# Silu through Tanh, and inverse square roots as a power on GpSimd, in a two-layer hybrid encoder on eight cores

## The chip, the cores and the metric

One Trainium2 chip, eight cores, each on one sequence of the batch and with no traffic between cores. A core has five engines that run their own queues strictly in order and wait for each other by semaphores: TensorE (PE), VectorE (DVE), ScalarE (ACT), GpSimd (POOL) and SyncE (SP). DMAs are issued from SP's and POOL's queues. The metric is the device time of the slowest core, in microseconds (us). About 2% is what a measurement of this kernel can tell from no change.

## What is computed

Two layers of x <- x + W_out . concat[SSD, differential attention, neighbourhood attention](W_in . RMSNorm(x)) on x of 2048 x 1024. Only the norms and the gates matter here:

```python
def _rmsnorm(x, w):
    y = xf * lax.rsqrt(jnp.mean(xf * xf, axis=-1, keepdims=True) + EPS)
    return y * w
...
    hdn = _rmsnorm(x, norm_w[i])                      # 1024 wide
...
    q = _rope(_rmsnorm(q, qk_norm_w[0]), cos, sin) * (d ** -0.5)   # 64 wide, q and k, both attentions
    o = _rmsnorm(o, subln_w) * (1.0 - lam_init)       # 128 wide
    return o * jax.nn.silu(g)                         # both attentions
...
    xbc = jax.nn.silu(_dwconv_centred(xbc, conv_w, conv_b))
    y = (y_f + y_b + D * xs) * jax.nn.silu(z)
    yg = yg * lax.rsqrt(jnp.mean(yg * yg, axis=-1, keepdims=True) + EPS)   # 512 wide
```

## The kernel before

Sixteen token tiles of 128 rows. All engine work goes through a small program class that records operations in program order, adds semaphore waits from declared reads and writes, and hands each engine its operations in that order; nothing is reordered, so an operation that waits holds up everything behind it on its engine. PSUM banks are exclusive: whoever reads one also blocks its next writer.

The inverse root of a norm is written as three ScalarE operations: Square (with an accumulator, or with a sum on DVE), Ln with scale 1/n and bias EPS, Exp with scale -0.5. The gates use the Silu function of ScalarE. The build puts a table load in front of an activation whose function is not in the loaded table.

The stages of a layer, in order:

- **phase_hdn** (layer 0 only): per tile Square, Ln, Exp on ACT, a scale on DVE (`STT(hb[b], xb, s1, nwb)`), eight PE transposes, an ACT copy. Just ahead of it, `pf_qkvg` issues four weight loads of w_in from POOL's queue; each waits for the landing of the one before.
- **prep_qkvg**, once for the differential ("diff") and once for the neighbourhood ("na") attention. Per tile PE makes four PSUM banks q, k, v, g in a rotation of seven; DVE copies q and k out; ACT copies v out. `chain(tt, i)` for q and then k: ACT Square, DVE sum to 128x8 (`RED`), ACT Ln and Exp, DVE multiply by the inverse root; with rope (diff) two half-width POOL multiplies, then two DVE operations; without (na) one DVE multiply. After every odd tile ACT runs Silu on two g banks, the previous tile's and its own. The first of these two banks is the v bank of the next tile, so PE's v matmuls, then the ACT copy of v, and behind it in ACT's queue the Square of the next q chain, wait for it. Transposes of the previous tile follow.
- **diff attention**: 256 iterations of S matmuls, an ACT Exp of 128x1024, and O matmuls; every 16 iterations a block ends. fin_stage1 (DVE) runs at once; fin_stage2 (four Squares, Ln, Exp on ACT) two iterations later; fin_stage3 (DVE scale and gate, PE transposes) two more later. Weight loads for the next stage stand at the start of POOL's queue here.
- **na attention**: Exp on ACT, table multiply on DVE; no norm, no Silu.
- **phase_ssd**: softplus and decays, then for each of two groups a convolution (whose Silu stays as it is), a state pass, and a main loop of 16 iterations. `iteration(cn, cc_)` prepares chunk cn and finishes chunk cc_ = cn - 1. On DVE in order: two `Gm` multiplies, the 128x2048 subtract `Dd`, `ya`, `yb`, `yy`, two 128x1024 `Mt` multiplies (which need ACT's Exp of Dd), and `yo` (which needs the inverse root). On POOL: three `Xt` multiplies, `ya+yb`, `yy*sz`. On ACT: Relu and Exp of 128x2048, Silu of z from PSUM bank 3, Square of yy, Ln, Exp, a copy for the chunk before. PE's z matmuls of the next chunk wait until bank 3 has been read.
- **phase_out**: per tile 32 matmuls, two DVE adds, a store; in layer 0 also the next layer's RMSNorm, as in phase_hdn, inside the same loop.

Of the kernel before, what the change touches and what calls it, by code (L numbers as in the profile page):

```python
# [486 lines left out]
def qk_norm_rope(c, src_ps, t_src, sq, t_sq, ss8, t_ss8, tbuf, t_tb, ubuf, t_ub, TC, TS_, t_tab, tt, dst, t_dst, rope):  # L487
    P = c.P
    P.op("act", ACT(sq, src_ps, AF.Square), reads=[t_src], writes=[t_sq])
    P.op("dve", RED(ss8, sq.rearrange("p (g d) -> p g d", d=64)), reads=[t_sq], writes=[t_ss8])  # L490
    P.op("act", ACT(ss8, ss8, AF.Ln, scale=1.0 / 64, bias=c.epsc), reads=[t_ss8, c.t_eps], writes=[t_ss8])
    P.op("act", ACT(ss8, ss8, AF.Exp, scale=-0.5), reads=[t_ss8], writes=[t_ss8])
    t3 = tbuf.rearrange("p (g d) -> p g d", d=64)
    P.op("dve", TT(t3, src_ps.rearrange("p (g d) -> p g d", d=64), bc(ss8.unsqueeze(2), [128, 8, 64]), ALU.mult),
         reads=[t_src, t_ss8], writes=[t_tb])
    if rope:
        u3 = ubuf.rearrange("p (g d) -> p g d", d=64)
        P.op("pool", TT(u3[:, :, 0:32], t3[:, :, 32:64], bc(TS_[:, tt, 0:32].unsqueeze(1), [128, 8, 32]), ALU.mult),
             reads=[t_tb, t_tab], writes=[t_ub])
        P.op("pool", TT(u3[:, :, 32:64], t3[:, :, 0:32], bc(TS_[:, tt, 32:64].unsqueeze(1), [128, 8, 32]), ALU.mult),  # L500
             reads=[t_tb, t_tab], writes=[t_ub])
        P.op("dve", TT(t3, t3, bc(TC[:, tt, :].unsqueeze(1), [128, 8, 64]), ALU.mult), reads=[t_tb, t_tab], writes=[t_tb])
        P.op("dve", TT(dst, tbuf, ubuf, ALU.add), reads=[t_tb, t_ub], writes=[t_dst])
    else:
        P.op("dve", TT(dst.rearrange("p (g d) -> p g d", d=64), t3, bc(TC.unsqueeze(1), [128, 8, 64]), ALU.mult),
             reads=[t_tb, t_tab], writes=[t_dst])
# [890 lines left out]
```

How the kernel before makes its waits and increments, by code:

```python
        def emit_stream(s, engobj):  # L159
            known = {}
            for o in streams[s]:
                waits = {}
                cand = list(need[o.idx])
                if o.isdma and o.prev_same_sem is not None:
                    cand.append(o.prev_same_sem)
                for p in cand:
                    k = p.semid
                    if known.get(k, 0) >= p.semval:
                        continue
                    if waits.get(k, (0, None))[0] < p.semval:
                        waits[k] = (p.semval, p)
                for k, (v, p) in waits.items():
                    engobj.wait_ge(sem_of(p), v)
                    known[k] = v
                    self.n_waits += 1
                ins = o.fn(engobj)
                if o.isdma:
                    ins.then_inc(dsems[o.semid[0]][o.semid[1]], 16)
                elif o.sig:
                    ins.then_inc(esem[o.semid], 1)
            if s == "sp":
                for o in final_waits:
                    engobj.wait_ge(sem_of(o), o.semval)
```

## Time and profile before

| what | value |
|---|---|
| two runs | 4368.13 and 4422.06 us, median 4395.1 us |
| span of the profiled execution, slowest core | 4355.3 us (cores 4331.3 to 4355.3) |
| PE busy | 2461.6 us, 57% |
| DVE busy | 1860.6 us, 43% |
| ACT busy | 1961.8 us, 45% |
| POOL busy | 715.2 us, 16% |
| mean granted clock by core | 0.742 to 0.746 |

Which of the two runs the profile belongs to is not recorded; its span is 12.8 us under the lower one and 66.8 us under the higher. No engine is busy for more than 57% of the span, so waits, not one engine's work, set the time. In the rows, "start us, us" are the start and the duration, x2 a run of two, and the bracket is the idle time before and who ended it.

### The profile page before, as it was taken

What the parts mean: (1) busy time and instruction counts of PE and PEld (TensorE: products, weight loads), DVE (VectorE), ACT (ScalarE), POOL (GpSimd) and SP (SyncE); (2) the same over time, 40 slices, a digit from 0 to 9 for tenths busy, and PEclk for the clock granted to TensorE, in tenths of its full rate; (3) what the DMA queues carried; (4) which work ended last, traced back from release to release, by engine and by line L of the source; (5) the groups of instructions that cost most, each with busy time, mean ns of one, the idle gap of its engine ahead of it and who ended that gap; (6) DMA issues with size and microseconds to landing.
All of it is one profiled execution on the core that took longest, in us unless ns stands there. A gap on an engine that the chain in (4) does not pass through costs nothing.

```text
span 4355.3 us, 54863 instructions; the slowest of 8 cores (4331.3 to 4355.3 us)
## 1 busy us (share of the span) xinstructions
PE 2461.6 (57%) x16848; PEld 1306.8 (30%) x16848; DVE 1860.6 (43%) x3555; ACT 1961.8 (45%) x2885; POOL 715.2 (16%) x656
## 2 busy tenths in 40 slices
PE   1665556675557347443654656555856583464439
PEld 1223333333444114111222223333334351232214
DVE  1453332365622663563113532333656316635641
ACT  3235556444423564463111346564444334654640
POOL 0120000000001551552001210000000005524530
PEclk9887888795558568666887877887965586686669
DMA  5002000004111342244322020000031113422345
...
DMA packets 185128, 244.91 MB, mean 56 GB/s; under 512 B 70268, under 2 KB 150140, under 8 KB 182792
## 3 DMA queue, kind: packets, MB, share of 16 engines
...
## 4 chain that ended last, share of the span: by engine, by line
PE 29%; ACT 23%; DVE 18%; issue 17%; DMA 7%; POOL 4%; DVEq 1%; ACTq 1%; SPq 0%; POOLq 0%
PE psall L233 19%; ACT arena L209 19%; DVE arena L213 9%; PE psall L232 8%; POOL arena L213 4%; ACT L209 4%; DVE arena L227 3%; DVE arena L223 2%; DMA arena<-na_tab 2%; DVE arena L245 2%; PE psall L237 2%; DVE arena L249 2%; DMA arena<-x 1%; DMA arena<-w_in 1%; DVE arena L218 1%
## 5 line engine op out<-in xcount | busy, mean ns | idle before, releaser
L233 PE MATMUL psall<-arena 128*128 128x512 bf16 (+3 forms) x8280 | 1838.0, 387 | 1052.0 <-ACT arena L209 558.9
L209 ACT ACTIVATE arena<-arena 128x8 f32<-128x8 f32 (+9 forms) x1232 | 740.3, 606 | 1420.6 <-DVE arena L213 635.1
L233 PEld LDWEIGHTS psall<-arena 128*128 128x128 bf16 (+1 forms) x8280 | 739.4, 112 | 1923.7 <-issue 1480.8
L209 ACT ACTIVATE arena<-psall 128x1024 bf16<-128x1024 f32 (+6 forms) x1196 | 941.8, 808 | 737.2 <-PE psall L233 454.1
L213 DVE TENSOR_TENSOR arena<-arena 128x512 f32<-128x512 f32 (+7 forms) x1192 | 905.2, 760 | 695.2 <-ACT arena L209 396.9
L232 PE MATMUL psall<-arena 128*128 128x129 bf16 (+4 forms) x7232 | 583.9, 235 | 421.8 <-ACT arena L209 352.8
L213 POOL TENSOR_TENSOR arena<-arena 128x512 bf16<-128x512 f32 (+2 forms) x568 | 660.9, 1175 | 865.5 <-DVE arena L213 803.2
L232 PEld LDWEIGHTS psall<-arena 128*128 128x128 bf16 (+1 forms) x7232 | 470.4, 111 | 632.4 <-issue 628.5
L213 DVE TENSOR_TENSOR arena<-psall,arena 128x512 f32<-128x512 f32 (+1 forms) x466 | 264.1, 578 | 705.3 <-PE psall L233 316.0
L227 DVE COPY arena<-psall 128x512 bf16<-128x512 bf16 (+3 forms) x386 | 199.5, 542 | 510.8 <-PE psall L232 438.3
L237 PE MATMUL psall<-arena 128*128 128x128 bf16 (+1 forms) x1336 | 148.8, 261 | 415.6 <-DVE arena L223 190.3
L223 DVE SCALAR_TENSOR_TENSOR arena<-arena 128x128 f32<-128x128 f32 (+3 forms) x354 | 192.0, 542 | 351.6 <-ACT arena L209 327.4
L209 ACT ACT_TABLE_LOAD x201 | 257.9, 1283 | 83.8 <-DVE arena L245 24.2
L241 POOL DMA_DIRECT2D arena<-w_in x46 | 40.7, 886 | 1426.1 <-issue 744.8
L237 PEld LDWEIGHTS psall<-arena 128*128 128x128 bf16 (+1 forms) x1336 | 108.3, 117 | 487.7 <-issue 469.0
L253 POOL MEMSET arena<- 128x2 bf16 (+4 forms) x30 | 7.6, 269 | 1198.0 <-issue 512.6
L245 DVE TENSOR_REDUCE arena<-arena 128x8 f32<-128x512 f32 (+1 forms) x130 | 88.0, 677 | 65.9 <-ACT arena L209 65.7
L213 DVE TENSOR_TENSOR arena<-arena,psall 128x512 f32<-128x512 f32 x120 | 82.7, 689 | 21.8 <-PE psall L233 16.0
L223 DVE SCALAR_TENSOR_TENSOR arena<-psall,arena 128x64 bf16<-128x64 f32 x256 | 72.6, 284 | 27.4 <-DVE arena L249 0.9
L218 DVE TENSOR_SCALAR arena<-arena 128x128 f32<-128x128 f32 (+1 forms) x138 | 38.5, 280 | 81.1 <-DMA arena<-diff_qk_norm 53.9
L249 DVE RECIPROCAL arena<-arena 128x1 f32<-128x1 f32 x256 | 42.0, 164 | 27.6 <-DVE arena L249 0.8
L209 ACT ACTIVATION_READ_ACCUMULATOR arena<-arena 128x1 f32 x224 | 42.5, 190 | 0.0
...
## 6 DMA issues: line engine op xcount, KB each, us to landing
...
arena<-x SPq DMA_DIRECT2D x48, 512.0 KB, 5.2
...
yT<-arena SPq DMA_DIRECT2D x128, 128.0 KB, 1.9
...
sf_d<-arena SPq DMA_DIRECT2D x64, 128.0 KB, 1.7
```

The source lines that it names most:

```text
L209: return lambda e: e.activation(out=out, in_=in_, func=func, **kw)
L213: return lambda e: e.tensor_tensor(out=out, in0=in0, in1=in1, op=op)
L218: return lambda e: e.tensor_scalar(out=out, in0=in0, scalar1=s1, scalar2=None, op0=op0)
L223: return lambda e: e.scalar_tensor_tensor(out=out, in0=in0, scalar=scalar, in1=in1, op0=op0, op1=op1)
L227: return lambda e: e.tensor_copy(out=out, in_=in_)
L232: return lambda e: e.matmul(out, lhsT, rhs, start=start, stop=stop, skip_group_check=True)
L233: return lambda e: e.matmul(out, lhsT, rhs, start=start, stop=stop)
L237: return lambda e: e.transpose(out, in_, ident)
L241: return lambda e: e.dma_start(out=out, in_=in_)
L245: return lambda e: e.tensor_reduce(out=out, in_=in_, axis=AX.X, op=(op or ALU.add))
L249: return lambda e: e.reciprocal(out=out, in_=in_)
L253: return lambda e: e.memset(ap, v)
```

## The change

Where ScalarE computed Ln and Exp for an inverse root, DVE now adds n*EPS to the sum of squares (`RSQ`) and POOL raises the result to the power -0.5 (`POW`, a tensor_tensor against a constant tile of -0.5). The factor sqrt(n) is folded into the weight tiles, once per stage. Silu(g) becomes (tanh(g/2) + 1) * g: Tanh on ACT into an SBUF tile, then one DVE operation that reads that tile and the PSUM bank; the factor one half is folded into weights or the ones column of V. The Silu of the convolution and the softplus are as before. The tiles gth and zth for the tanh have one buffer each.

```diff
+def RSQ(out, in_, add):
+    return lambda e: e.tensor_scalar(out=out, in0=in_, scalar1=add, scalar2=None, op0=ALU.add)
+def POW(out, in_, ex):
+    return lambda e: e.tensor_tensor(out=out, in0=in_, in1=ex, op=ALU.pow)
...
+    c.mhalf = A.alloc([128, 8], F32)
+    P.op("pool", MEMSET(c.mhalf, -0.5), writes=[c.t_eps])
...
+    P.op("dve", TS(nwb, nwb, 32.0, ALU.mult), reads=[t_nwb], writes=[t_nwb])
...
-        P.op("act", ACT(s1, s1, AF.Ln, scale=1.0 / DM, bias=c.epsc), reads=[t_ss[tt], c.t_eps], writes=[t_ss[tt]])
-        P.op("act", ACT(s1, s1, AF.Exp, scale=-0.5), reads=[t_ss[tt]], writes=[t_ss[tt]])
+        P.op("dve", RSQ(s1, s1, DM * EPS), reads=[t_ss[tt]], writes=[t_ss[tt]])
+        P.op("pool", POW(s1, s1, c.mhalf[:, 0:1]), reads=[c.t_eps, t_ss[tt]], writes=[t_ss[tt]])
...
-        P.op("act", ACT(s8, s8, AF.Ln, scale=1.0 / 64, bias=c.epsc), reads=[t_s8, c.t_eps], writes=[t_s8])
-        P.op("act", ACT(s8, s8, AF.Exp, scale=-0.5), reads=[t_s8], writes=[t_s8])
+        P.op("dve", RSQ(s8, s8, 64 * EPS), reads=[t_s8], writes=[t_s8])
+        P.op("pool", POW(s8, s8, c.mhalf[:, 0:8]), reads=[c.t_eps, t_s8], writes=[t_s8])
...
-                    P.op("act", ACT(G[:, t2, :], ps[gbank[t2]], AF.Silu), reads=[tps[gbank[t2]]], writes=[t_G[t2]])
+                    P.op("act", ACT(gth, ps[gbank[t2]], AF.Tanh, scale=0.5), reads=[tps[gbank[t2]]], writes=[t_gth])
+                    P.op("dve", STT(G[:, t2, :], gth, 1.0, ps[gbank[t2]], ALU.add, ALU.mult), reads=[t_gth, tps[gbank[t2]]], writes=[t_G[t2]])
...
-        P.op("act", ACT(r3, r3, AF.Ln, scale=1.0 / 128, bias=c.epsc), reads=[t_r, c.t_eps], writes=[t_r])
-        P.op("act", ACT(r3, r3, AF.Exp, scale=-0.5), reads=[t_r], writes=[t_r])
+        P.op("dve", RSQ(r3, r3, 128 * EPS), reads=[t_r], writes=[t_r])
+        P.op("pool", POW(r3, r3, c.mhalf[:, 0:4]), reads=[c.t_eps, t_r], writes=[t_r])
...
-                P.op("act", ACT(sz[bn], ps[3], AF.Silu), reads=[tps[3]], writes=[t_sz[bn]])
+                P.op("act", ACT(zth, ps[3], AF.Tanh, scale=0.5), reads=[tps[3]], writes=[t_zth])
+                P.op("dve", STT(sz[bn], zth, 1.0, ps[3], ALU.add, ALU.mult), reads=[t_zth, tps[3]], writes=[t_sz[bn]])
...
-                P.op("act", ACT(ssn[:, 0:1], ssn[:, 0:1], AF.Ln, scale=1.0 / 512, bias=c.epsc), reads=[t_ssn, c.t_eps], writes=[t_ssn])
-                P.op("act", ACT(ssn[:, 0:1], ssn[:, 0:1], AF.Exp, scale=-0.5), reads=[t_ssn], writes=[t_ssn])
+                P.op("dve", RSQ(ssn[:, 0:1], ssn[:, 0:1], 2048 * EPS), reads=[t_ssn], writes=[t_ssn])
+                P.op("pool", POW(ssn[:, 0:1], ssn[:, 0:1], c.mhalf[:, 0:1]), reads=[c.t_eps, t_ssn], writes=[t_ssn])
```

The same exchange stands in phase_out (`s1`, as in phase_hdn). An unused function, qk_norm_rope, is removed.

POOL's queue at the start of the program, before, up to the differential prep (128x1 memsets are constants, the DMAs are the weight loads of the first prep, 128x8x32 are rope halves):

```order
L253 MEMSET arena 128x1 x2
L241 DMA arena<-w_in 128x8x512 x4
L253 MEMSET arena 128x64
L213 TENSOR_TENSOR arena<-arena 128x8x32 x64
L241 DMA arena<-w_in 128x8x512 x4
```

The same place with the change (L257 are the powers):

```order
L261 MEMSET arena 128x1 x2
L261 MEMSET arena 128x8
L241 DMA arena<-w_in 128x8x512 x4
L257 TENSOR_TENSOR arena<-arena 128x1 x16
L261 MEMSET arena 128x64
L257 TENSOR_TENSOR arena<-arena 128x8
L213 TENSOR_TENSOR arena<-arena 128x8x32 x2
```

The sixteen powers of phase_hdn now stand behind the four weight loads, and one power stands ahead of each pair of rope halves.

DVE's queue in the differential prep, before, from the second q sum of an odd tile to the copies of the next (128x8 is `RED`, 128x512 x3 the multiply and the rope pair, 128x4x128 the copies of transposes):

```order
L245 TENSOR_REDUCE arena<-arena 128x8
L213 TENSOR_TENSOR arena<-arena 128x512 x3
L227 COPY arena<-psall 128x4x128 x2
L227 COPY arena<-psall 128x512 x2
L245 TENSOR_REDUCE arena<-arena 128x8
```

The same place with the change:

```order
L245 TENSOR_REDUCE arena<-arena 128x8
L253 TENSOR_SCALAR arena<-arena 128x8
L213 TENSOR_TENSOR arena<-arena 128x512 x3
L223 SCALAR_TENSOR_TENSOR arena<-arena,psall 128x512 x2
L227 COPY arena<-psall 128x4x128 x2
```

The two products that empty the g banks stand on DVE behind the whole k chain of the odd tile; before, ACT emptied the banks beside that chain.

DVE's queue in the SSD main loop, one iteration, before (128x128 x2 is `Gm`, 128x2048 `Dd`, 128x512 x3 `ya`, `yb`, `yy`, 128x1024 `Mt`, the last row `yo`):

```order
L213 TENSOR_TENSOR arena<-psall,arena 128x128 x2
L213 TENSOR_TENSOR arena<-arena 128x2048
L213 TENSOR_TENSOR arena<-psall,arena 128x512 x3
L213 TENSOR_TENSOR arena<-arena 128x1024 x2
L223 SCALAR_TENSOR_TENSOR arena<-arena 128x512
```

The same iteration with the change:

```order
L213 TENSOR_TENSOR arena<-psall,arena 128x128 x2
L213 TENSOR_TENSOR arena<-arena 128x2048
L213 TENSOR_TENSOR arena<-psall,arena 128x512 x3
L213 TENSOR_TENSOR arena<-arena 128x1024 x2
L223 SCALAR_TENSOR_TENSOR arena<-arena,psall 128x512
L253 TENSOR_SCALAR arena<-arena 128x1
L223 SCALAR_TENSOR_TENSOR arena<-arena 128x512
```

The gate product and the add stand between `Mt` and `yo`; on POOL one power stands between `yy*sz` and the next three `Xt`.

## Rows read from the trace of the kernel before

**Rows 1.** The page's chain that ended last: shares by engine, then by line

```profile
PE 29%; ACT 23%; DVE 18%; issue 17%; DMA 7%; POOL 4%; DVEq 1%; ACTq 1%; SPq 0%; POOLq 0%
PE psall L233 19%; ACT arena L209 19%; DVE arena L213 9%; PE psall L232 8%; POOL arena L213 4%; ACT L209 4%; DVE arena L227 3%; DVE arena L223 2%; DMA arena<-na_tab 2%; DVE arena L245 2%; PE psall L237 2%; DVE arena L249 2%; DMA arena<-x 1%; DMA arena<-w_in 1%; DVE arena L218 1%
```

**Rows 2.** The page's costliest groups: table loads; busy, mean ns, idle before

```profile
L209 ACT ACT_TABLE_LOAD x201 | 257.9, 1283 | 83.8 <-DVE arena L245 24.2
```

**Rows 3.** Timeline of phase_hdn, and POOL's at the start of layer 1

```profile
16.00 1.28 DVE L223 SCALAR_TENSOR_TENSOR arena<-arena 128x1024 bf16<-128x1024 f32 x1 [11.75 <-ACT arena L209]
25.61 0.88 POOL L241 DMA_DIRECT2D arena<-w_in  x1 [19.59 <-DMA arena<-w_in]
...
49.37 0.87 POOL L241 DMA_DIRECT2D arena<-w_in  x1 [10.66 <-DMA arena<-w_in]
...
2281.86 0.87 POOL L241 DMA_DIRECT2D arena<-w_in  x1 [9.63 <-DMA arena<-w_in]
...
2299.94 0.87 POOL L241 DMA_DIRECT2D arena<-w_in  x1 [7.72 <-DMA arena<-w_in]
```

**Rows 4.** Timeline of the differential prep, two odd-tile to even-tile turns

```profile
271.56 0.69 DVE L213 TENSOR_TENSOR arena<-arena 128x512 f32<-128x512 f32 x1 [2.08 <-ACT arena L209]
...
288.69 0.68 DVE L245 TENSOR_REDUCE arena<-arena 128x8 f32<-128x512 f32 x1
...
290.17 0.69 DVE L213 TENSOR_TENSOR arena<-arena 128x512 f32<-128x512 f32 x1 [0.80 <-ACT arena L209]
291.00 1.58 POOL L213 TENSOR_TENSOR arena<-arena 128x256 f32<-128x256 f32 x2 [3.83 <-DVE arena L213]
291.38 1.09 ACT L209 ACTIVATE arena<-psall 128x512 bf16<-128x512 f32 x2
...
292.69 1.49 DVE L213 TENSOR_TENSOR arena<-arena 128x512 f32<-128x512 f32 x2 [1.83 <-POOL arena L213]
```

**Rows 5.** Timeline of the neighbourhood prep, the same turn

```profile
934.63 0.68 DVE L245 TENSOR_REDUCE arena<-arena 128x8 f32<-128x512 f32 x1
...
936.12 1.49 DVE L213 TENSOR_TENSOR arena<-arena 128x512 f32<-128x512 f32 x2 [0.80 <-ACT arena L209]
937.33 1.09 ACT L209 ACTIVATE arena<-psall 128x512 bf16<-128x512 f32 x2
```

**Rows 6.** Groups by line and shape: busy us, mean ns, idle before

```profile
L213 POOL TENSOR_TENSOR arena<-arena 128x512 f32<-128x512 f32 x128 | 162.6, 1271 | 421.0 <-DVE arena L213 421.0
L213 POOL TENSOR_TENSOR arena<-arena 128x256 f32<-128x256 f32 x128 | 92.3, 721 | 392.0 <-DVE arena L213 382.2 <-POOL arena L213 0.9
...
L213 DVE TENSOR_TENSOR arena<-psall,arena 128x512 f32<-128x512 f32 x338 | 227.4, 689 | 676.1 <-PE psall L233 299.3 <-PE psall L232 279.8 <-POOL arena L213 97.0
...
L213 DVE TENSOR_TENSOR arena<-arena 128x1 f32<-128x1 f32 x130 | 20.8, 160 | 15.8 <-ACT arena L209 2.3 <-DVE arena L249 0.3
```

**Rows 7.** Timeline of the differential attention: two small dependent DVE operations

```profile
408.49 0.43 DVE L249 RECIPROCAL arena<-arena 128x1 f32<-128x1 f32 x2
409.02 0.16 DVE L213 TENSOR_TENSOR arena<-arena 128x1 f32<-128x1 f32 x1
```

**Rows 8.** Timeline of phase_out, layer 0: sum of squares to scale

```profile
2102.12 0.19 ACT L209 ACTIVATION_READ_ACCUMULATOR arena<-arena 128x1 f32 x1
...
2103.09 1.28 DVE L223 SCALAR_TENSOR_TENSOR arena<-arena 128x1024 bf16<-128x1024 f32 x1 [2.03 <-ACT arena L209]
```

**Rows 9.** SSD main loop: the group of `yo` by shape

```profile
L223 DVE SCALAR_TENSOR_TENSOR arena<-arena 128x512 bf16<-128x512 f32 x64 | 59.6, 931 | 122.3 <-ACT arena L209 122.3
```

**Rows 10.** SSD main loop: timeline of one iteration

```profile
1518.92 5.35 POOL L213 TENSOR_TENSOR arena<-arena 128x512 f32<-128x512 f32 x4 [1.00 <-DVE arena L213]
...
1519.77 2.41 DVE L213 TENSOR_TENSOR arena<-arena 128x1024 bf16<-128x1024 bf16 x2 [1.06 <-ACT arena L209]
...
1522.20 1.28 ACT L209 ACT_TABLE_LOAD   x1
...
1524.19 0.75 DVE L223 SCALAR_TENSOR_TENSOR arena<-arena 128x512 bf16<-128x512 f32 x1 [2.01 <-ACT arena L209]
```

More of the change, by code:

```diff
@@ L484, in pf_out @@
     return tWo
[L487 to L506, printed above, removed]
 def prep_qkvg(c, W, tW, qT, t_qT, kT, t_kT, vcopy, t_V, G, t_G, tabs, t_tab, rope):
@@ L525, in prep_qkvg @@
     dsts = ((qT, t_qT), (kT, t_kT))
+    gth = A.alloc([128, 512], F32)
+    t_gth = T()
     nbank = 0
@@ L610, in phase_diff @@
     P.op("sp", DMA(wqk, c.diff_qk_norm[l:l + 1, :].partition_broadcast(128)), writes=[t_misc])
-    P.op("dve", TS(wqk[:, 0:64], wqk[:, 0:64], 0.125, ALU.mult), reads=[t_misc], writes=[t_misc])
+    P.op("dve", TS(wqk[:, 64:128], wqk[:, 64:128], 8.0, ALU.mult), reads=[t_misc], writes=[t_misc])
     tabs = A.alloc([128, 4, NT * 64], F32)
@@ L646, in phase_diff @@
     P.op("sp", DMA(swb, c.diff_subln[l:l + 1, :].partition_broadcast(128)), writes=[t_swb])
-    P.op("dve", TS(swb, swb, 1.0 - lam_init, ALU.mult), reads=[t_swb], writes=[t_swb])
+    P.op("dve", TS(swb, swb, 0.5 * math.sqrt(128.0) * (1.0 - lam_init), ALU.mult), reads=[t_swb], writes=[t_swb])
     ps, tps = c.ps, c.tps
@@ L844, in phase_na @@
     t_Y = [T() for _ in range(NT)]
-    P.op("pool", MEMSET(V[:, :, :, 64:65], 1.0), writes=t_V)
+    P.op("pool", MEMSET(V[:, :, :, 64:65], 2.0), writes=t_V)
     t_misc = T()
@@ L848, in phase_na @@
     P.op("sp", DMA(wqk, c.na_qk_norm[l:l + 1, :].partition_broadcast(128)), writes=[t_misc])
-    P.op("dve", TS(wqk[:, 0:64], wqk[:, 0:64], 0.125, ALU.mult), reads=[t_misc], writes=[t_misc])
+    P.op("dve", TS(wqk[:, 64:128], wqk[:, 64:128], 8.0, ALU.mult), reads=[t_misc], writes=[t_misc])
     ps, tps = c.ps, c.tps
@@ L967, in phase_ssd @@
     P.op("sp", DMA(snw, c.ssd_norm_w[l:l + 1, :].partition_broadcast(128)), writes=[t_snw])
+    P.op("dve", TS(snw, snw, math.sqrt(512.0), ALU.mult), reads=[t_snw], writes=[t_snw])
     cbb = A.alloc([128, 1536], F32)
@@ L1201, in phase_ssd @@
         ssn = A.alloc([128, 2], F32)
+        zth = A.alloc([128, 512], F32)
+        t_zth = T()
         t_ssn = T()
@@ L1298, in phase_out @@
         P.op("sp", DMA(nwb, c.norm_w[l + 1:l + 2, :].partition_broadcast(128)), writes=[t_nwb])
+        P.op("dve", TS(nwb, nwb, 32.0, ALU.mult), reads=[t_nwb], writes=[t_nwb])
         sqj = A.alloc([128, DM], F32)
@@ L1344, in phase_out @@
             P.op("act", ACT(sqj, ot[b], AF.Square, accum_out=s1), reads=[t_ot[b]], writes=[t_sqj, t_ssx[tt]])
-            P.op("act", ACT(s1, s1, AF.Ln, scale=1.0 / DM, bias=c.epsc), reads=[t_ssx[tt], c.t_eps], writes=[t_ssx[tt]])
-            P.op("act", ACT(s1, s1, AF.Exp, scale=-0.5), reads=[t_ssx[tt]], writes=[t_ssx[tt]])
+            P.op("dve", RSQ(s1, s1, DM * EPS), reads=[t_ssx[tt]], writes=[t_ssx[tt]])
+            P.op("pool", POW(s1, s1, c.mhalf[:, 0:1]), reads=[c.t_eps, t_ssx[tt]], writes=[t_ssx[tt]])
             P.op("dve", STT(hb[b], ot[b], s1, nwb, ALU.mult, ALU.mult), reads=[t_ot[b], t_ssx[tt], t_nwb], writes=[t_hb[b]])
```

## The prediction

> **What bounds the kernel now.** I read the chain that ended last first. No engine carries it: PE has 29%, ACT 23%, DVE 18% of the span, and 4% of the span, some 174 us, is ACT on L209 without a tile, which is table loads [rows 1]. There are 201 of them at 1.28 us, 257.9 us together [rows 2]. So the kernel is a row of loops in which one engine hands to the next, and what an edit is worth must be read in each loop: who waits when ACT is done sooner. That I did with the timeline, loop by loop, and with the groups by shape for prices.
>
> **What is exchanged for what.** In every norm, the way from a finished sum to the DVE operation that needs the inverse root is now 0.78 to 0.80 us without a table load: in phase_out the accumulator read ends at 2102.31 and the scale starts at 2103.09 [rows 8], in the prep the idle time of the multiply is 0.80 us, and 2.08 us where a load lies in it [rows 4]. The difference, 1.28 us, is the load alone. The Trainium skill (ScalarE: Activation LUTs, What ACT_TABLE_LOAD costs) gives about 2.66 us for a switch, with a drain of 1.38 us beside the load. No such drain shows in these two gaps; by the page, 32 prep turns would get back another 44 us.
>
> The new way is: DVE notices its own sum (0.10 us, as between two small dependent operations [rows 7]), adds (0.16 us, the 128x1 operation [rows 6]), POOL takes over (0.14 us, end of the multiply to the rope halves [rows 4]), the power p, and back to DVE (0.11 us [rows 4]). That is 0.51 us + p, against 0.78 to 0.80 us.
>
> **The price of a power, p.** No row shows one. From below: a plain POOL product costs 1271 ns at 512 columns and 721 ns at 256 [rows 6], thus about 171 ns plus 2.15 ns a column; at that price p is 0.17 us at 1 column (p1), 0.18 at 4 (p4), 0.19 at 8 (p8). From above: the dearest of these rows, 1.27 us, which would make eight powers as dear as 512 products. A logarithm, a product and an exponential in software are many products, so I take the row in between, the shorter of the two, for eight columns: p8 = 0.72 us (about 32 products a power). For fewer columns, part of the excess may be fixed: p1 lies between 0.24 (all by the column) and 0.72, I take 0.48; p4 = 0.58.
>
> **Loop by loop.**
>
> *phase_hdn, start.* POOL issues four weight loads, each after the landing of the one before, and is done at 50.2 us [rows 3]; before, nothing waited for that. Now the first power stands behind them in POOL's queue, and the first scale, at 16.00 us before [rows 3], behind the power; ACT, PE and every later tile follow the scale. The second load is issued at 25.61 us; with the x loads stalled too, the next two gaps could shrink from about 12 us to what layer 1 shows, 9.63 + 0.87 = 10.5 down to 7.72 + 0.87 = 8.6 us [rows 3], so the queue is free between 25.61 + 2 x 8.6 + 0.87 = 43.7 and 50.2 us. Loss 28 to 35 us, once; I take 30.
>
> *Tiles of phase_hdn and phase_out, 32.* The way above is in the serial loop both times: 0.51 + p1 - 0.78, so 32 x (p1 - 0.27) = +6.7 us.
>
> *Differential prep, 8 odd-to-even turns in each of two layers.* Before, Silu's first half frees the bank 3.27 us after the odd tile's k sum starts (288.69 to 291.38 + 0.58 [rows 4], half of the pair). Then PE's v matmuls, the v copy and the next Square follow, and after them the next q sum. Now the bank is freed by DVE's product, which stands behind the k chain: sum 0.68, way 0.51 + p8, from the multiply at 290.17 to the end of the rope at 294.18 4.01, product 0.69 [rows 4, 6] = 5.89 + p8, so 2.6 + p8 later. Given back: the load ahead of the next q multiply, 2.08 - 0.51 - p8, and 0.29 - p8 in each of the two other chains of the pair (the fourth is in the sum). Net 0.45 + 4 p8 a pair: 16 x 3.33 = +53.3 us. The second product waits for its Tanh, since gth has one buffer; PE's and ACT's way to the next Square covers that. If PE's matmuls came first, it would add some 0.8 us a pair.
>
> *Neighbourhood prep, 16 turns.* No rope: the bank was freed 937.33 + 0.58 - 934.63 = 3.28 us after the k sum starts [rows 5] and will be after 0.68 + 0.51 + p8 + 1.49 + 0.69 = 3.37 + p8, 0.09 + p8 later, with the same given back. Net -2.06 + 4 p8: 16 x 0.82 = +13.1 us. At p8 below 0.51 this turns into a gain.
>
> *Differential attention, 32 blocks.* ACT is rid of Ln and Exp, but PE's transposes wait for DVE's eight operations behind the root, so p4 - 0.27 counts: +9.9 us. If the transposes have room, ACT's share gives up to 0.5 us a block back instead. The weight loads in POOL's queue end before the first block does.
>
> *SSD main loop, 4 x 15 full iterations.* Both loads and the Ln and Exp lie between ACT's Exp and `yo`. But DVE shows what they cost: it runs in order, and idles ahead of `yo` for 122.3 / 64 = 1.91 us [rows 9]. That is all there is to get, not 2.57 us of loads. Into this gap go the gate product (0.69), the add (0.16; it doesn't wait, since Square is done by then), and 0.14 + p1 + 0.11: 1.10 + p1. Gain 0.81 - p1. Moreover the three `Xt`, which ran at 1520.2 to 1524.3 behind `yy*sz` [rows 10], beside `Mt`, now run behind the power, beside `yo` and `Dd`; `yo` costs 0.75 us at 1524.19, as `Xt` ends, but 0.93 in the mean [rows 9, 10]; against that `Mt` is freed of them, so I charge 0.1. And PE's z matmuls wait for DVE's product, not for Silu; as the next `Mt` waits for `Dd`, Relu and Exp anyway, that is covered. 60 x (p1 - 0.71) = -13.8 us.
>
> The convolution's Silu and the softplus keep their few loads. Folding factors into weights costs one small DVE operation a stage, beside DMAs and first matmuls.
>
> **Sum.** 30 + 6.7 + 53.3 + 13.1 + 9.9 - 13.8 = +99 us. In general it is -56 + 92 p1 + 32 p4 + 128 p8. The span of 4355.3 us fits the lower run, 4368.1 us, so I add to that: **4467 us**, +2.3%; against the shown median, 4395.1, it is +1.6%. With p at the lower bound and 28 us at the start the sum is -12 (4356 us), with 1.27 us throughout and 35 us +269 (4637 us).
>
> **Rivals.**
>
> *A: the power is cheap (not slower).* With p8 = 0.5, p1 = 0.34, p4 = 0.42 the sum is +53: 4421 us, within 2%. Below about 0.65 us for eight columns it decides so. For it: POOL's fixed price is only some 0.17 us. Chance 0.38.
>
> *B: the power is dearer than any plain POOL row.* A loop over elements, not over columns, would do it. At twice the dearest row, 2.54 us, the sum is 252 x 2.54 - 56 = +584: 4952 us. Nothing in the trace excludes it. Chance 0.20.
>
> *C: the loads come back in full (faster).* The chain gives them 174 us [rows 1]; less the 30 us at the start this makes 4224 us. Against it: in the SSD loop DVE's gap caps it, and in the prep the gate's product moves behind DVE's chain. It needs powers at the lower bound and products beside other work. Chance 0.06. The Trainium skill (ScalarE: Activation LUTs, What ACT_TABLE_LOAD costs) would make it larger still, 201 x 2.66 us = 535 us and an estimate of 3833 us; the gaps of 0.80 and 2.08 us don't bear it out.
>
> *D: the loads stay in the SSD loop*, because Tanh and Exp come from different tables. Two an iteration as now; the one behind Exp hides beside `Mt`, the other stands before the next Exp, 64 x 1.28 = 82 us on top of the forecast: 4549 us. Chance 0.03. The Trainium skill (ScalarE: Activation LUTs, Table sets: the hidden batching unit) lists Tanh with Exp in one set, which speaks against it; no trace here has a Tanh.
>
> **Numbers.** My forecast, a power of 0.65 to 1.3 us for eight columns, has 0.33. About 2% (87 us) is what a measurement can tell. Slower: 0.33 + 0.20 + 0.03, less 0.04 for the forecast's lower edge, = 0.52. Same: 0.38 and that edge, less a little: 0.41. Faster: 0.07. The range of 4360 to 4720 us holds the forecast, D, nearly all of A and a third of B, some 0.78; for the forecast alone it is 4450 to 4637.
>
> **What would show it.** Right: table loads fall from 201 to under 20; no scale before about 44 us; in the differential prep a pair of tiles longer by some 3 us, with DVE waiting on POOL ahead of each multiply; the SSD loop shorter by some 0.2 us an iteration, with DVE's wait ahead of `yo` now on POOL. The first number to read is the mean of the POOL operation of 128x8. Wrong would be: p8 under 0.5 us, a first scale before 30 us, PE's v matmuls in the prep starting before DVE's product, or an SSD loop that loses, which would mean that `Xt` behind the power or PE's z matmuls are late.

## The result and the profile after

The changed kernel takes 4653.0 us (median of 4633.57 and 4672.47) against 4395.1: ratio 1.0595, 95% interval 1.0406 to 1.0785, slower. The profiled run is the one of 4633.57 us; its slowest core spans 4632.0 us, 276.7 more than before. Busy of it: PE 2517.1 us (54%), DVE 1988.4 (43%), ACT 1586.7 (34%; 1961.8 before), POOL 1091.1 (24%; 715.2 before). ACT lost 190 of its 201 table loads, and the kernel is slower all the same. In some executions the cores of one die show a lower granted clock than the others and take longer (in the profiles of e3, 0.71 against 0.73, and e7, 0.72 against 0.74), so these two are also compared by the cores of the other die. The chain that ended last, by engine, then ACT's group of loads (busy, mean ns | idle before), against [rows 1, 2]:

```profile
PE 33%; DVE 21%; issue 15%; POOL 12%; ACT 10%; DMA 7%; DVEq 1%; ACTq 0%; POOLq 0%; SPq 0%
...
L209 ACT ACT_TABLE_LOAD x11 | 14.1, 1283 | 20.0 <-DMA arena<-x 13.2 <-PE psall L233 6.3
```

POOL's share rises from 4% to 12%, ACT's falls from 23% to 10%. The prices, by shape (L257 is the power; the last row is the preps' product with Tanh, which reads `arena,psall`; the three before it are `Dd`, `Mt` and `yo`), against [rows 6, 9]:

```profile
L257 POOL TENSOR_TENSOR arena<-arena 128x8 f32<-128x8 f32 x128 | 209.4, 1636 | 632.7 <-DVE arena L253 632.7
L257 POOL TENSOR_TENSOR arena<-arena 128x1 f32<-128x1 f32 x96 | 52.8, 550 | 446.9 <-DVE arena L253 446.9
L257 POOL TENSOR_TENSOR arena<-arena 128x4 f32<-128x4 f32 x32 | 32.4, 1011 | 894.5 <-DVE arena L253 894.5
...
L213 DVE TENSOR_TENSOR arena<-arena 128x2048 f32<-128x2048 f32 x64 | 160.4, 2506 | 18.7 <-DMA arena<-csT_d 18.5 <-issue 0.2
L213 DVE TENSOR_TENSOR arena<-arena 128x1024 bf16<-128x1024 bf16 x128 | 124.1, 969 | 69.1 <-ACT arena L209 62.1 <-DVE arena L213 0.5
L223 DVE SCALAR_TENSOR_TENSOR arena<-arena 128x512 bf16<-128x512 f32 x64 | 86.5, 1351 | 52.1 <-POOL arena L257 50.5 <-POOL arena L261 1.6
L223 DVE SCALAR_TENSOR_TENSOR arena<-arena,psall 128x512 bf16<-128x512 f32 x64 | 43.8, 684 | 27.2 <-ACT arena L209 27.2
```

So p1, p4 and p8 are 0.55, 1.01 and 1.64 us: about 0.40 us and 0.155 us a column. Eight columns cost more than the 512-column product that the prediction took as its upper bound.

To see where the time went, the execution is cut into stages at DMAs that mark their borders: the first load of diff_qk_norm ends phase_hdn, the next w_in load from POOL ends the differential prep, na_qk_norm its attention, na_tab the neighbourhood prep; the SSD stage here runs from the first read of csT_d to the first of yT. Three of the changed kernel's marks:

```profile
142.10 0.33 SPq L241 DMA_DIRECT2D arena<-diff_qk_norm  x1
...
449.01 0.97 POOL L241 DMA_DIRECT2D arena<-w_in  x1 [7.53 <-DVE arena L227]
...
950.23 0.33 SPq L241 DMA_DIRECT2D arena<-na_qk_norm  x1
```

All runs so, in us, layer 0 (the second layer's stages lie within 7 us of it, but for the SSD stage of e4, which takes 574.0 there); the ratio is of whole times to the kernel before on the same chip:

| run | ratio (95%) | span | hdn | diff prep | diff att. | na prep | SSD |
|---|---|---|---|---|---|---|---|
| before | 1 | 4355.3 | 105.3 | 248.6 | 478.1 | 170.3 | 569.2 |
| after | 1.0595 (1.0406-1.0785) | 4632.0 | 142.1 | 306.9 | 501.2 | 210.4 | 563.1 |
| e1 power twice | 1.1419 (1.134-1.1499) | 4956.7 | 152.6 | 362.5 | 518.1 | 268.2 | 584.7 |
| e2 plain product | 1.0044 (1.0005-1.0083) | 4376.3 | 135.9 | 259.6 | 487.6 | 159.4 | 554.7 |
| e3 loads spread | 1.0626 (1.0547-1.0706) | 4654.7 | 110.4 | 306.8 | 501.3 | 210.5 | 566.0 |
| e4 attention later | 1.0426 (1.0338-1.0514) | 4587.4 | 141.1 | 306.9 | 466.5 | 210.8 | 562.0 |
| e5 roots only | 1.0524 (1.0432-1.0617) | 4590.0 | 141.8 | 280.7 | 502.8 | 185.0 | 596.4 |
| e6 gates only | 1.0129 (1.0069-1.019) | 4441.9 | 104.8 | 272.2 | 475.4 | 176.7 | 577.0 |
| e7 gate at head | 1.0415 (1.0342-1.0488) | 4584.5 | 142.0 | 288.3 | 502.4 | 196.1 | 564.7 |
| e8 one-table mix | 0.9845 (0.9775-0.9916) | 4301.0 | 106.1 | 246.9 | 474.0 | 151.9 | 564.5 |
| e9 chains beside | 1.0158 (1.0093-1.0223) | 4435.4 | 142.6 | 247.5 | 501.3 | 173.4 | 565.0 |
| e10 before, beside | 0.9571 (0.9499-0.9643) | 4202.0 | 105.1 | 200.2 | 477.0 | 127.6 | 570.7 |
| e11 change, covered | 0.9808 (0.9746-0.9871) | 4286.7 | 109.7 | 231.4 | 466.0 | 159.6 | 566.1 |
| e12 best mix | 0.9471 (0.9408-0.9534) | 4140.1 | 106.0 | 199.7 | 465.3 | 126.2 | 569.3 |

### The profile page after: what moved, and what is told of

Its sections match the earlier page's. It is cut to its first block, busy times and chain, and to the rows that moved or that the text cites. A ratio compares the mean times of both kernels' runs of the same rounds, so it can differ in the third digit from the quotient of the medians.

```text
span 4632.0 us, 54887 instructions; the slowest of 8 cores (4603.7 to 4632.0 us)
## 1 busy us (share of the span) xinstructions
PE 2517.1 (54%) x16848; PEld 1335.7 (29%) x16848; DVE 1988.4 (43%) x3943; ACT 1586.7 (34%) x2183; POOL 1091.1 (24%) x913
## 4 chain that ended last, share of the span: by engine, by line
PE 33%; DVE 21%; issue 15%; POOL 12%; ACT 10%; DMA 7%; DVEq 1%; ACTq 0%; POOLq 0%; SPq 0%
PE psall L233 23%; ACT arena L209 10%; DVE arena L213 9%; PE psall L232 8%; POOL arena L213 6%; POOL arena L257 5%; DVE arena L223 4%; DVE arena L227 2%; DMA arena<-w_in 2%; DMA arena<-na_tab 2%; PE psall L237 2%; DVE arena L245 2%; DVE arena L249 2%; DVEq L173 1%; DVE arena L218 1%
## 5 line engine op out<-in xcount | busy, mean ns | idle before, releaser
L233 PE MATMUL psall<-arena 128*128 128x512 bf16 (+3 forms) x8280 | 1860.5, 392 | 1175.2 <-DVE arena L253 382.6
L233 PEld LDWEIGHTS psall<-arena 128*128 128x128 bf16 (+1 forms) x8280 | 743.2, 112 | 2059.9 <-issue 1628.9
L209 ACT ACTIVATE arena<-arena 128x512 f32<-128x512 f32 (+5 forms) x720 | 611.6, 856 | 1440.8 <-DVE arena L213 780.0
L232 PE MATMUL psall<-arena 128*128 128x129 bf16 (+4 forms) x7232 | 612.2, 242 | 375.6 <-ACT arena L209 320.5
L213 POOL TENSOR_TENSOR arena<-arena 128x512 bf16<-128x512 f32 (+2 forms) x568 | 743.6, 1317 | 288.7 <-DVE arena L213 229.0
L257 POOL TENSOR_TENSOR arena<-arena 128x8 f32<-128x8 f32 (+2 forms) x256 | 294.6, 1151 | 1974.2 <-DVE arena L253 1974.2
L232 PEld LDWEIGHTS psall<-arena 128*128 128x128 bf16 (+1 forms) x7232 | 490.5, 114 | 597.6 <-issue 593.2
L223 DVE SCALAR_TENSOR_TENSOR arena<-arena 128x128 f32<-128x128 f32 (+3 forms) x354 | 218.9, 618 | 182.9 <-POOL arena L257 150.2
L237 PEld LDWEIGHTS psall<-arena 128*128 128x128 bf16 (+1 forms) x1336 | 113.1, 121 | 634.0 <-issue 616.3
L253 DVE TENSOR_SCALAR arena<-arena 128x8 f32<-128x8 f32 (+2 forms) x256 | 41.9, 164 | 170.8 <-ACT arena L209 156.5
L223 DVE SCALAR_TENSOR_TENSOR arena<-arena,psall 128x512 f32<-128x512 f32 (+1 forms) x128 | 87.4, 683 | 27.2 <-ACT arena L209 27.2
L218 DVE TENSOR_SCALAR arena<-arena 128x128 f32<-128x128 f32 (+3 forms) x142 | 41.3, 291 | 100.0 <-DMA arena<-diff_qk_norm 52.9
```

Source lines behind the costliest of these rows:

```text
L213: return lambda e: e.tensor_tensor(out=out, in0=in0, in1=in1, op=op)
L218: return lambda e: e.tensor_scalar(out=out, in0=in0, scalar1=s1, scalar2=None, op0=op0)
L223: return lambda e: e.scalar_tensor_tensor(out=out, in0=in0, scalar=scalar, in1=in1, op0=op0, op1=op1)
L232: return lambda e: e.matmul(out, lhsT, rhs, start=start, stop=stop, skip_group_check=True)
L233: return lambda e: e.matmul(out, lhsT, rhs, start=start, stop=stop)
L237: return lambda e: e.transpose(out, in_, ident)
```

## Experiments on the price of the power

**e1**, the power twice:

```diff
+        P.op("pool", POW(c.scr[:, 0:8], s8, c.mhalf[:, 0:8]), reads=[c.t_eps, t_s8], writes=[c.t_scr])
         P.op("pool", POW(s8, s8, c.mhalf[:, 0:8]), reads=[c.t_eps, t_s8], writes=[t_s8])
```

> Every power is issued twice in a row; the first copy goes to a scratch tile that nobody reads, so the result does not change. Theory (the power stands in series in every norm, and costs what it lasts): the changed kernel shows 0.55, 1.01 and 1.64 us for 1, 4 and 8 columns, so 92 x 0.55 + 32 x 1.01 + 128 x 1.64 = +293 us on the changed kernel, from 4634 to about 4925 us (its own profiled run). Rival G (the gate's product, which now stands on DVE behind the k chain, is what costs; the power mostly lies beside other work): less than +100 us. Rival P (POOL and DVE disturb each other): DVE's operations get longer, the chains do not.

Measured: span +324.7 us. The preps gained 55.6 and 57.8 us, where 32 chains of 1.64 us make 52.4; the attention 16.9 (16 x 1.01 = 16.2), the SSD stage 21.6 (32 x 0.55 = 17.6). So a power more stands in series, with its full length or a little over, in every loop, and G falls. P falls too: DVE's operations keep their means (`yo` 1351 ns in both runs, the 128x2048 subtract 2506 and 2497).

**e2**, a plain product of a constant (0.17) in its place; the inverse roots are left out:

```diff
-    return lambda e: e.tensor_tensor(out=out, in0=in_, in1=ex, op=ALU.pow)
+    return lambda e: e.tensor_tensor(out=out, in0=ex, in1=ex, op=ALU.mult)
```

> The power is replaced by a plain product of the constant tile with itself, same size, same place, same waits; the inverse roots are left out (a constant stands for them). Theory: a product of 1 to 8 columns costs about 0.17 to 0.20 us (171 ns plus 2.15 ns a column), so 92 x 0.38 + 32 x 0.83 + 128 x 1.45 = -247 us against the changed kernel, from 4634 to about 4387 us, near the kernel before (4368 to 4422). Rival G (gate on DVE): still above 4550 us. Rival C of the prediction (loads saved come back in full once the power is cheap): 4260 us or less.

```profile
L257 POOL TENSOR_TENSOR arena<-arena 128x8 f32<-128x8 f32 x128 | 25.6, 200 | 619.1 <-DVE arena L253 619.1
L257 POOL TENSOR_TENSOR arena<-arena 128x1 f32<-128x1 f32 x96 | 18.5, 193 | 427.2 <-DVE arena L253 427.2
L257 POOL TENSOR_TENSOR arena<-arena 128x4 f32<-128x4 f32 x32 | 6.5, 202 | 892.3 <-DVE arena L253 892.3
```

Measured: span -255.7 us, 4376.3. At 0.19 to 0.20 us a product, the change is still not faster than the kernel before (ratio 1.0044): rival C falls at any price of a power, G falls again, and what the power itself costs is nearly the whole loss, 255.7 of 276.7 us. The stages also test the prediction's formula at a second price (below).

**e5 and e6**, each half alone: e5 is the changed kernel with Silu back on ACT, e6 the kernel before with

```diff
-                    P.op("act", ACT(G[:, t2, :], ps[gbank[t2]], AF.Silu), ...
+                    P.op("act", ACT(gth, ps[gbank[t2]], AF.Tanh, scale=0.5), ...
+                    P.op("dve", STT(G[:, t2, :], gth, 1.0, ps[gbank[t2]], ALU.add, ALU.mult), ...
```

> One half of the change alone: the roots are powers on POOL, the gates stay Silu on ACT (their factors of one half are taken out again). Theory: phase_hdn and the differential attention lose what the changed kernel loses (+32 us with the second layer's norm at nothing, and +23 us a layer), because the gate has no part in them; in the preps Silu no longer stands behind any Ln or Exp and frees the bank early, but four powers a pair of tiles still cost 4 x (0.51 + 1.64 - 0.80) = 5.4 us less the load of 1.28 us: +4.1 us a pair, 32 pairs over both preps and layers, +131 us at most, half of it if the bank gains. In all +150 to +220 us on the kernel before (4368 to 4422). Rival G (the gate's product on DVE is the main cost): under +90 us.

> The other half alone: gates with Tanh and a product on DVE, the roots stay Ln and Exp on ACT. Theory: Tanh needs another table than Ln, so the loads stay (about 200); phase_hdn and attention as before within 3 us a layer; in a differential prep pair the bank is freed 2.6 + 0.29 us later and the load ahead of the next multiply stays, +2.9 us a pair or +23 us a layer; in the other prep +0.4 us a pair, +3 us a layer; in the SSD loop the product of 0.69 us and a load ahead of the next Exp, +0.7 to 2.0 us an iteration, +20 to 60 us a layer. In all +90 to +170 us on the kernel before. Rival P (the power is everything): within 20 us of the kernel before.

Measured: e5 +5.2%, some 229 us and a little above its range, so that rival G falls here too, with phase_hdn and attention as in the changed kernel, the differential prep +32 us and the other +15 a layer. Missed: its SSD stage loses 27 us a layer, since Silu's loads stay, and one of them now lies between Relu and Exp, so that `Mt` waits 2.06 us for ACT where it waited 1.06 before [rows 10]:

```profile
1691.56 1.28 ACT L209 ACT_TABLE_LOAD   x1
...
1694.93 1.49 DVE L213 TENSOR_TENSOR arena<-arena 128x1024 bf16<-128x1024 bf16 x2 [2.06 <-ACT arena L209]
```

e6 +1.3%, some 56 us, where at least 90 were expected; it is more than the 20 us of rival P, which falls. Its differential prep has +23.6 us and the other +6.4, near the 23 and 3 reckoned; the SSD stage only +8, not 20 to 60. It has 189 loads. The Trainium skill (ScalarE: Activation LUTs, Table sets: the hidden batching unit) lists Tanh in a set with Exp, and Ln in another one. The trace agrees: 189 loads here, and 11 in the changed kernel, whose loops have no Ln left. In the SSD stage each half loses, and both together win 5 and 2 us (mean of eight cores, 568.5 to 563.9 and 564.5 to 562.1): there the loads leave only when both are done.

## Experiments on the places

**e3**, weight loads spread over phase_hdn:

```diff
-        if "diff" in phases:
+        if "diff" in phases and l > 0:
             pf_qkvg(c, l, "diff")
...
+        if tt in (0, 4, 7, 10):
+            j = (0, 4, 7, 10).index(tt)
...
+            P.op("poolq", DMA(c.W8[:, :, j * 512:(j + 1) * 512],
...
```

> The four weight loads of the first prep are issued by POOL at tiles 0, 4, 7 and 10 of phase_hdn instead of ahead of all its powers. Theory (the start of phase_hdn waits for POOL's queue and for nothing else): first scale back at about 16 to 18 us instead of 48.7, whole time -31 us (28 to 35). Rival L (the weights now land too late and the first prep waits for them, or the loads slow the x tiles): under -10 us.

```profile
16.26 0.56 POOL L257 TENSOR_TENSOR arena<-arena 128x1 f32<-128x1 f32 x1 [10.17 <-DVE arena L253]
17.00 1.28 DVE L223 SCALAR_TENSOR_TENSOR arena<-arena 128x1024 bf16<-128x1024 f32 x1 [0.89 <-POOL arena L257]
...
34.38 0.92 POOL L241 DMA_DIRECT2D arena<-w_in  x1
```

Measured: first scale at 17.00 us, phase_hdn -31.7 us, and the differential prep unchanged (306.8). The ratio does not show it (1.0626, against 1.0595), but the median span of cores 4 to 7 does: 4583.5 us against 4620.4, -36.9. So the start of phase_hdn waited for POOL's queue, and rival L falls; of the ratio itself these runs can't tell so small a gain.

**e4**, attention's last steps one key step later:

```diff
-            deferred.append((i + 4, (lambda b_=blk, h_=h, q_=qb: fin_stage3(b_, h_, q_))))
-            deferred.append((i + 6, (lambda b_=blk, h_=h, q_=qb: fin_stage4(b_, h_, q_))))
+            deferred.append((i + 5, (lambda b_=blk, h_=h, q_=qb: fin_stage3(b_, h_, q_))))
+            deferred.append((i + 7, (lambda b_=blk, h_=h, q_=qb: fin_stage4(b_, h_, q_))))
```

> In the differential attention the last steps of a block (scale, gate, transposes, copy) are put one key step later behind PE's matmuls, so that the power and DVE's operations have 1.1 us or more of extra room; nothing else moves. Theory (PE's transposes wait for DVE because the power is late, and each wait costs PE more than its own length, since PE then runs slower for two steps): the block gets back to about 29.2 us from 30.65, -1.4 x 32 = -45 us; at least the part above the formula, -12 us, if some wait stays. Rival: the block is longer for another reason (POOL or ACT), no change within 5 us.

Measured: -34.7 us a layer, to 466.5, below the kernel before (478.1), and more than the 45 us expected for both layers. The mechanism is in the windows at a block's end (length, PE, PEld, DVE, ACT and POOL busy, granted clock, DMA), first of before, then after, then e4; a clock of 1.00 is 2.4 GHz, 0.50 is 1.2 GHz:

```profile
388.00:390.00 2.00, 1.81 (x14) 1.20 (x15) 1.49 (x5) 1.07 (x3) 0.00 (x0) 0.50 1.18 196
390.00:391.20 1.20, 1.20 (x11) 0.82 (x10) 0.44 (x2) 0.92 (x1) 0.00 (x0) 0.50 0.21 38
391.20:393.00 1.80, 1.49 (x13) 0.65 (x12) 0.42 (x1) 1.06 (x2) 0.00 (x0) 0.86 0.02 7
```

```profile
481.50:484.00 2.50, 2.47 (x18) 1.67 (x18) 1.54 (x5) 1.57 (x2) 0.44 (x1) 0.50 1.24 208
484.00:485.50 1.50, 0.09 (x2) 0.04 (x2) 1.03 (x4) 0.25 (x1) 0.00 (x0) 0.50 1.10 182
...
487.00:489.00 2.00, 2.00 (x16) 1.21 (x13) 0.00 (x0) 1.50 (x2) 0.00 (x0) 0.50 0.19 66
489.00:490.50 1.50, 1.50 (x14) 0.92 (x12) 0.00 (x0) 1.00 (x2) 0.00 (x0) 0.58 0.00 0
```

```profile
483.00:485.00 2.00, 2.00 (x17) 1.23 (x16) 1.01 (x4) 1.25 (x2) 0.00 (x0) 0.50 0.59 96
...
485.60:487.00 1.40, 1.11 (x12) 0.74 (x13) 0.00 (x0) 1.28 (x2) 0.00 (x0) 0.92 0.16 58
```

Between blocks PE waits 8 to 9 us, and its clock is down when it starts again. Before, PE runs on without a gap, and the clock is back by 391.7. After, PE starts earlier (ACT has no Ln and Exp), then stands still for 1.41 us ahead of its transposes, which wait for DVE, and two further steps run at 1.2 GHz. In e4's block no gap is left, and the clock is back sooner. How long PE runs at 1.2 GHz behind each pause, worked out from the mean granted clock of the 14 us that follow: 4.3 us before, 9.3 after, 8.0 in e2, 4.8 in e4 (means of fifteen block ends of layer 0). Timeline of after (the second row is the transposes, L232 are O matmuls, 1.05 us at half clock, 0.61 at full):

```profile
482.04 0.35 DVE L223 SCALAR_TENSOR_TENSOR arena<-arena 128x128 f32<-128x128 f32 x1 [1.29 <-POOL arena L257]
485.49 0.58 PE L237 MATMUL psall<-arena 128*128 128x128 bf16 x4 [1.41 <-DVE arena L213]
...
488.07 1.05 PE L232 MATMUL psall<-arena 128*128 128x129 bf16 x8
...
490.96 0.61 PE L232 MATMUL psall<-arena 128*128 128x129 bf16 x8
```

**e7**, the gate of a tile (`gate`: Tanh and product of one bank) at the head of the next one (e5 to e7 leave attention alone):

```diff
+            if tt >= 1:
+                gate(tt - 1)
             for i in range(2):
                 P.op("dve", CP(raw[i][b], ps[banks[i]]), ...
```

> The changed kernel, but in the preps the gate of a tile (Tanh and product) stands at the head of the next tile, ahead of its copies and chains, one tile at a time instead of two behind the odd tile's k chain. Theory of the prediction (the bank is freed late, and PE's v matmuls wait for it): the pair gets back its 2.6 + 1.6 = 4.2 us in the differential prep and 0.1 + 1.6 = 1.7 us in the other, 16 x 5.9 = -95 us on the changed kernel (4634). Rival S (the loop is bound by the series of sum, add, power, multiply on DVE and POOL anyway): -20 us or less.

Measured: the median span of cores 0 to 3 falls from 4616.4 to 4549.5 us, by 67, and the two preps by 18.6 and 14.3 us a layer (15.5 and 16.0 in layer 1). That is two thirds of what the theory gave (-95), and more than rival S. The bank was late, but behind it stands the series of the chains: a tile, from one gate product to the next, still takes 16.56 us, with DVE idle for 1.88 us ahead of every multiply.

```profile
311.28 0.68 DVE L223 SCALAR_TENSOR_TENSOR arena<-arena,psall 128x512 bf16<-128x512 f32 x1
...
316.28 0.69 DVE L213 TENSOR_TENSOR arena<-arena 128x512 f32<-128x512 f32 x1 [1.88 <-POOL arena L257]
...
327.84 0.68 DVE L223 SCALAR_TENSOR_TENSOR arena<-arena,psall 128x512 bf16<-128x512 f32 x1
```

## Experiments on the order

**e8**, one table without dear powers; **e9** and **e10**, the chains of q and k side by side in the changed kernel and in the one before; **e11**, all covers; **e12**, the best of both. The core of e9 to e12, with the new loops in words (e10 and e12 have Ln and Exp for the root):

```diff
-            for i in range(2):
-                chain(tt, i)
+        for i in range(2): Square of q, of k
+        for i in range(2): RED, RSQ, POW of q, of k
+        for i in range(2): multiply (DVE) and rope halves (POOL) of q, of k
+        for i in range(2): the rest
```

> A version meant to keep one table without powers where they are dear: roots as before (Ln and Exp on ACT) in phase_hdn, both preps, attention and phase_out; the gates of the preps by Exp, Ln and Exp, which stand in that table (g times exp(-ln(1 + exp(-g)))), with one product on DVE at the head of the next tile; attention's last steps one key step later; the SSD loop as in the changed kernel (Tanh, power of one column). Theory: phase_hdn, phase_out as before; attention -12 us a layer against the kernel before; SSD loop -3 to -6 us a layer; preps lose the loads (1.28 us a tile) and the wait of PE's v matmuls for the bank, -20 to -50 us a layer for both. In all -70 to -130 us, 4240 to 4300 us. Rival A (ACT becomes the bound of the preps with three passes of 0.55 us a gate): preps not shorter, -25 to -40 us in all. Rival S as above: the same -25 to -40 us.

> The changed kernel, but in both preps the q and the k chain of a tile are issued side by side: both squares, then sum, add and power of q and of k, then both multiplies, then the rest. Nothing is left out, and no power is cheaper. Theory (the power costs what it lasts only because DVE has nothing else to do meanwhile): DVE sums k while POOL raises q, and POOL raises k while DVE multiplies q, so at least one of a tile's two powers of 1.64 us is covered: -26 us a layer in each prep, and in the differential prep the wait for the rope halves (1.83 us before) too; differential prep 307 to 215-265 us a layer, the other 210 to 160-185 us, -110 to -230 us in all. Rival (POOL's busy time itself is the bound, or PE waits for the gate's bank in any order): under -40 us.

> The kernel before with the same reordering and nothing else: Silu, Ln and Exp stay on ACT. It shows what the order is worth without powers. Theory: the root's 0.80 us and the rope wait of 1.83 us are covered in part, -1 to -3 us a tile: differential prep 248 to 200-235 us a layer, the other 170 to 150-165 us. If it gains as much as the run on the changed kernel does, the order hides no power there; theory: the changed kernel gains at least 30 us a layer more.

> The changed kernel with all covers at once: chains side by side, the gate at the head of the next tile, attention's last steps one key step later, the weight loads spread over phase_hdn. Every operation of the change is still there, all 256 powers. Theory (all of its loss is order, none is the work itself): -32 us in phase_hdn, -70 us in attention, -110 to -230 us and a little more through the gate in the preps: 4250 to 4400 us, at or below the kernel before. Rival (contention between POOL and DVE or the powers' work is a loss of its own): above 4450 us.

> The one-table mix (Ln and Exp roots in phase_hdn, preps and phase_out, the preps' gates by Exp, Ln and Exp with a product at the head of the next tile, Tanh and power of one column in the SSD loop, attention's last steps one key step later) with the chains side by side and the power of four columns in attention, where it is covered now. Theory: preps another 30 to 70 us a layer below the mix (its 247 and 152 us), attention 466 instead of 475 us: 4130 to 4220 us. Rival (ACT, with three passes a gate, becomes the bound of the preps): less than -40 us against the mix, 4260 to 4300 us.

Measured: e8 4302.3 us (-1.6%), just above its range: 18.4 us a layer in the neighbourhood prep, next to nothing in the differential one (246.9 against 248.6; together 20, the lower edge of its theory), and about 4 in attention, where 12 were expected. With all gates and roots of the preps in one table it has 10 loads. e9 -196.6 us of span, within its range, but not for its reason: e10 gains 48.4 and 42.7 us a layer without any power, e9 59.4 and 37.0. So side by side is worth some 90 us a layer as an order, and covers the power by only 5 us in layer 0 and 11 in layer 1, not the 30 expected. e11 and e12 come out within their ranges. Their rows (e11 in the first fence) say why the cover is small; one tile of the differential prep each:

```profile
250.01 0.69 DVE L245 TENSOR_REDUCE arena<-arena 128x8 f32<-128x512 f32 x1 [0.28 <-ACT arena L209]
251.12 3.24 POOL L257 TENSOR_TENSOR arena<-arena 128x8 f32<-128x8 f32 x2 [6.04 <-DVE arena L253]
252.86 0.69 DVE L213 TENSOR_TENSOR arena<-arena 128x512 f32<-128x512 f32 x1 [0.98 <-POOL arena L257]
254.32 3.66 POOL L213 TENSOR_TENSOR arena<-arena 128x256 f32<-128x256 f32 x4
254.46 1.13 DVE L213 TENSOR_TENSOR arena<-arena 128x512 f32<-128x512 f32 x1 [0.91 <-POOL arena L257]
...
262.92 0.69 DVE L245 TENSOR_REDUCE arena<-arena 128x8 f32<-128x512 f32 x1 [0.28 <-ACT arena L209]
```

```profile
250.14 1.28 DVE L245 TENSOR_REDUCE arena<-arena 128x8 f32<-128x512 f32 x2 [0.23 <-ACT arena L209]
251.62 1.29 DVE L213 TENSOR_TENSOR arena<-arena 128x512 f32<-128x512 f32 x2 [0.20 <-ACT arena L209]
252.46 3.72 POOL L213 TENSOR_TENSOR arena<-arena 128x256 f32<-128x256 f32 x4 [7.20 <-DVE arena L213]
...
261.06 1.28 DVE L245 TENSOR_REDUCE arena<-arena 128x8 f32<-128x512 f32 x2 [0.23 <-ACT arena L209]
```

A tile takes 12.91 us in e11 and 10.92 in e12. POOL raises q and k one after the other (3.24 us), and DVE has only k's sum and one multiply to put beside it, so it idles for 0.98 and 0.91 us, where e12 idles for 0.20 once; and the rope halves start behind the powers. Cover is worth what the covering work lasts. e11, with all 256 powers, takes 4294.9 us, -1.9%: order can give back more than the change lost, but the same order without powers in phase_hdn and the preps (e12, 4143.8 us, -5.3%) is faster by 3.5%. And e12's preps are no shorter than those of e10 (199.7 and 126.2 us against 200.2 and 127.6), which still has all 201 loads: once the chains stand side by side, taking the loads out of the preps in this way wins nothing there, and what e12 adds lies in attention (465.3 against 477.0).

## Why the prediction was right, point by point

The verdict and the range held; the number, 4467 us, was 186 us low, and part of this is luck. The forecast stood on a power of 0.65 to 1.3 us for eight columns, and by that bound reached 4637 us at most; 4653 lies in the part of the range that was meant for rival B. At the forecast's own price the loss was +2.3%, hardly more than a measurement can tell: that the verdict came out clear is owed to a price outside the bound. The formula can be put to three prices (us; measured is the difference of stages between before and after, or e2, layer 0 and 1, and in the last row that of the spans):

| term | forecast | with p of the trace | after | with p of e2 | e2 |
|---|---|---|---|---|---|
| phase_hdn, start and tiles | +33.4 | +34.5 | +36.8 | +28.8 | +30.6 |
| phase_out, layer 0 | +3.4 | +4.5 | +3.6 | -1.2 | -0.7 |
| diff prep, a layer | +26.6 | +56.0 | +58.3, +59.3 | +10.0 | +11.0, +12.3 |
| na prep, a layer | +6.6 | +35.9 | +40.1, +41.5 | -10.1 | -10.9, -10.5 |
| diff attention, a layer | +5.0 | +11.9 | +23.1, +21.9 | -1.1 | +9.5, +6.9 |
| SSD loop, a layer | -6.9 | -4.8 | -6.1, -2.7 | -15.5 | -14.5, -12.3 |
| sum | +99 | +237 | +276.7 | -6 | +21.0 |

- **The price, mis-sized.** p8 was taken as 0.72 us and is 1.64: 128 x 0.92 = 118 us. p4 (1.01 for 0.58) and p1 (0.55 for 0.48) add 14 and 6. The step that failed is the bound from above: "the dearest of these rows, 1.27 us" held for products, not for a power, and eight columns cost more. Rival B's name came true, its price did not: eight columns cost 1.64 and not 2.54, and one column less than half of 1.27.
- **phase_hdn's start, right.** The first power stood behind POOL's fourth load, and the first scale came at 48.73 us (16.00 in [rows 3]); e3 takes the loads away and has it at 17.00:

```profile
25.26 0.88 POOL L241 DMA_DIRECT2D arena<-w_in  x1 [19.22 <-DMA arena<-w_in]
...
47.09 0.87 POOL L241 DMA_DIRECT2D arena<-w_in  x1 [9.33 <-DMA arena<-w_in]
47.98 0.58 POOL L257 TENSOR_TENSOR arena<-arena 128x1 f32<-128x1 f32 x1
48.73 1.28 DVE L223 SCALAR_TENSOR_TENSOR arena<-arena 128x1024 bf16<-128x1024 f32 x1 [32.81 <-POOL arena L257]
```

- **The preps, right in mechanism.** Answering [rows 4]: DVE waits for POOL ahead of the multiply (1.88 us for 0.80), the gate's product stands behind the k chain, and PE's v matmuls behind the product, 338.04 - 330.44 = 7.60 us after the k sum starts (5.89 + 1.64 = 7.53 by the forecast):

```profile
330.44 0.68 DVE L245 TENSOR_REDUCE arena<-arena 128x8 f32<-128x512 f32 x1
333.28 0.69 DVE L213 TENSOR_TENSOR arena<-arena 128x512 f32<-128x512 f32 x1 [1.88 <-POOL arena L257]
...
337.21 0.68 DVE L223 SCALAR_TENSOR_TENSOR arena<-arena,psall 128x512 bf16<-128x512 f32 x1
...
338.04 3.57 PE L233 MATMUL psall<-arena 128*128 128x512 bf16 x8 [9.84 <-DVE arena L223]
```

- **Attention, half missed.** The slope in p4 is right (e1, and e2 against after: 13.6 us for 16 x 0.81), but 8 to 11 us a layer come on top at either price. The forecast let PE's wait cost its own length; behind the gap ahead of the transposes PE also stays at 1.2 GHz for longer, 9.3 us with a gap of 1.41 us, 8.0 in e2, where the gap is 0.57 us in most blocks, 4.8 in e4, where it is gone or under 0.3. With the gap gone the forecast's other branch holds, up to 0.5 us a block from ACT: 8 us a layer, and with the 4 us that the same move wins in e8, with Ln and Exp, that is e4's -11.6 against the kernel before.
- **The SSD loop, right in sign and size.** DVE's gap ahead of `yo` falls from 1.91 [rows 9] to 52.1 / 64 = 0.81 us and now ends on the power. `Xt` behind the power stretches `yo` (931 to 1351 ns) and `Dd` (2295 to 2506); the two `Mt`, freed of it (1220 to 969 each), give back 0.50 us. With the product (0.68) and the add (0.15): -1.10 + 0.42 + 0.21 - 0.50 + 0.68 + 0.15 = -0.14 us an iteration; the forecast had -0.23.

```profile
1690.00 0.55 POOL L257 TENSOR_TENSOR arena<-arena 128x1 f32<-128x1 f32 x1 [2.15 <-DVE arena L253]
...
1690.66 1.44 DVE L223 SCALAR_TENSOR_TENSOR arena<-arena 128x512 bf16<-128x512 f32 x1 [0.81 <-POOL arena L257]
```

- **Rivals.** A and C needed a cheap power; e2 shows that even 0.2 us would not have made the change faster; "not slower", as A had it, it would have been. D did not come: 11 loads are left.

Open: some 18 us of the 276.7, outside attention, are spread over the stages as small excesses over the formula, and no run tells them apart.
